# A small projection of 24 columns moved from column-tiled fp32 matmuls to full-width fp32r matmuls on split halves

## The edit

The small weights are split on GpSimd into two fp32r halves that lie side by side, 24 + 24 = 48 columns for each contraction tile (`ws_hl`). TensorE multiplies 128 columns from there (48 wanted, the others belong to following tiles and are not read) with the high and with the low half of the activations that the large projections use, which hold the norm's gain already; so the product with the gain is gone. The sum over the two halves of 24 rows is made by the later contractions, over 48 rows (`pick`) and 49 (`wlr_sb`, with the bias) instead of 120 and 128. `ws_hl` also takes the place of a tile that the gated-linear-attention stage used for itself. A constant of 128x64 replaces blocks of the identity, and VectorE copies it where it added two halves of the identity before.

```diff
-SM = 32
-SMALL_ROWS = P - 8
+SM = 2 * NSM
...
-        ws = sb("ws", [P, KT * SM])
-        halves = sb("halves", [P, 768], F32R)
+        ws_raw = sb("ws_raw", [P, KT * NSM])
+        ws_hl = sb("ws_hl", [P, KT * SM + P - SM], F32R)
...
-        wlr_sb = sb("wlr_sb", [P, HEADS * DK])
-        smT = sb("smT", [P, SEQ])
+        wlr_sb = sb("wlr_sb", [SM + 1, HEADS * DK])
+        smT = sb("smT", [SM + 1, SEQ])
...
             def small_weights(l):
-                each = ws[:, :].rearrange("p (k c) -> p k c", c=SM)
+                hl = ws_hl[:, 0:KT * SM].rearrange("p (k c) -> p k c", c=SM)
+                raw = ws_raw[:, :].rearrange("p (k c) -> p k c", c=NSM)
                 pool.wait_ge(ws_in, l * 16 + 16)
-                pool.wait_ge(norm_in, 16)
-                pool.tensor_tensor(each, each, pcol_all[:, l, 0:KT].unsqueeze(2).broadcast_to([P, KT, SM]), ALU.mult) \
-                    .then_inc(ws_ready, 1)
+                if l:
+                    pool.wait_ge(S_PE.sem, S_PE.at(l - 1, "small"))
+                    pool.wait_ge(A_PE.sem, A_PE.at(l - 1, f"{TILES-1}.cum"))
+                pool.tensor_tensor(hl[:, :, 0:NSM], raw, zeros[:, :].unsqueeze(2).broadcast_to([P, KT, NSM]),
+                                   ALU.add).then_inc(ws_hi_done, 1)
+                pool.wait_ge(ws_hi_done, l + 1)
+                pool.tensor_tensor(hl[:, :, NSM:SM], raw, hl[:, :, 0:NSM].bitcast(F32),
+                                   ALU.subtract).then_inc(ws_ready, 1)
...
-                for k in range(0, KT, 4):
-                    for i in range(4):
-                        rows = slice(SM * i, SM * i + SM)
-                        last = nc.tensor.matmul(mix[0][rows, :], ws[:, (k + i) * SM:(k + i) * SM + SM], xT[:, k + i],
-                                                start=(k == 0), stop=(k + 4 == KT))
+                    pe.wait_ge(zeros_done, 2)
+                for k in range(KT):
+                    c = slice(k * SM, k * SM + P)
+                    for i, a in enumerate((actT_hi, actT_lo)):
+                        last = nc.tensor.matmul(mix[0][:, :], ws_hl[:, c], a[:, k], start=(k == 0 and i == 0),
+                                                stop=(k == KT - 1 and i == 1))
                 last.then_inc(S_PE.sem, S_PE.one("small"))
...
-                                                    smT[0:SMALL_ROWS, t * P:t * P + P], pick, start=True, stop=True)
+                                                    smT[0:SM, t * P:t * P + P], pick, start=True, stop=True)
...
-                dve.tensor_tensor(smT[0:SMALL_ROWS, :], mix[0][0:SMALL_ROWS, :], rrow[0:SMALL_ROWS, :], ALU.mult).then_inc(*si("smT"))
+                dve.tensor_tensor(smT[0:SM, :], mix[0][0:SM, :], rrow[0:SM, :], ALU.mult).then_inc(*si("smT"))
...
-                        last = nc.tensor.matmul(p_out[js, r, ns], U["NT"][x][js, h, js], ident[js, js],
+                        last = nc.tensor.matmul(p_out[js, r, ns], U["NT"][x][js, h, js], ident_half[js, :],
...
-                    dve.tensor_tensor(X2_cols, ident[:, 0:CH].unsqueeze(1).broadcast_to([P, 8, CH]),
-                                      ident[:, CH:P].unsqueeze(1).broadcast_to([P, 8, CH]), ALU.add) \
-                        .then_inc(*gi(f"u{u}.xi"))
+                    dve.tensor_copy(X2_cols, ident_half.unsqueeze(1).broadcast_to([P, 8, CH])).then_inc(*gi(f"u{u}.xi"))
```

More of the change, by code:

```diff
@@ L255, in hybrid_trunk @@
         half = cf_sb[:, 1920:1922]
-        pick = cf_sb[0:SMALL_ROWS, 1922:1930]
+        pick = cf_sb[0:SM, 1922:1930]
+        ident_half = cf_sb[:, 1930:1994]
         m_x = [mask_sb[:, 128 * i:128 * i + 128] for i in range(LEVELS)]
@@ L303, in hybrid_trunk @@
                  QD=s13[:, 0:256], KI=s13[:, 256:512], KE=s13[:, 512:768],
-                 GH=halves[:, 0:256], GL=halves[:, 256:512], UPTO=halves[:, 512:640], AFTER=halves[:, 640:768],
+                 GH=ws_hl[:, 0:256], GL=ws_hl[:, 256:512], UPTO=ws_hl[:, 512:640], AFTER=ws_hl[:, 640:768],
                  QKT=s12[:, 1536:2048], GATE=unit(13, 3), SQO=gen[1], AT=gen[0],
@@ L332, in hybrid_trunk @@
         w_ready = sem("w_ready")
-        ws_ready = sem("ws_ready")
+        ws_hi_done, ws_ready = sem("ws_hi_done"), sem("ws_ready")
         ws_in = sem("ws_in")
@@ L425, in _ @@
                         sp.wait_ge(ws_ready, l + 1)
-                        if l:
-                            sp.wait_ge(S_PE.sem, S_PE.at(l - 1, "small"))
-                        sp.dma_start(ws[:, :], wsmall[l:l + 1].rearrange("a p n -> p (a n)")).then_inc(ws_in, 16)
+                        sp.dma_start(ws_raw[:, :], wsmall[l:l + 1].rearrange("a p n -> p (a n)")).then_inc(ws_in, 16)
         @block.gpsimd
@@ L435, in _ @@
             pool.memset(zeros[:, :], 0.0).then_inc(zeros_done, 1)
+            pool.memset(ws_hl[:, KT * SM:].bitcast(F32), 0.0).then_inc(zeros_done, 1)
+            pool.wait_ge(zeros_done, 2)
             def masks():
@@ L635, in gdn @@
                                 js = slice(CH * j, CH * j + CH)
-                                nc.tensor.matmul(end_fin[js, 4 * x + h], X2[js, n, r], ident[js, js],
+                                nc.tensor.matmul(end_fin[js, 4 * x + h], X2[js, n, r], ident_half[js, :],
                                                  start=True, stop=True)
@@ L1859, in constants @@
     f.append((s // CH == c[:, 0:2]).astype(np.float32))
-    f.append((s % SM == RANK + c[:, 0:2 * HEADS]).astype(np.float32))
+    f.append(((s == RANK + c[:, 0:2 * HEADS]) | (s == NSM + RANK + c[:, 0:2 * HEADS])).astype(np.float32))
+    f.append((s % CH == c[:, 0:CH]).astype(np.float32))
     u = []
@@ L1883 @@
     sm = np.concatenate([win[..., OFF["alr"]:OFF["alr"] + RANK], win[..., OFF["dbeta"]:OFF["dbeta"] + 2 * HEADS]], -1)
-    wsmall = np.zeros((L, P, KT, SM), np.float32)
-    wsmall[..., 0:NSM] = sm.transpose(0, 2, 1, 3)
-    wsmall = wsmall.reshape(L, P, KT * SM)
+    wsmall = np.ascontiguousarray(sm.transpose(0, 2, 1, 3)).reshape(L, P, KT * NSM)
     pcol = np.zeros((L, P, NPC), np.float32)
@@ L1907 @@
     prow[:, PR["one_less"]] = [1.0 - i for i in init]
-    wlr = np.zeros((L, P, HEADS * DK), np.float32)
-    for i in range(0, P, SM):
-        wlr[:, i:i + RANK] = a["gla_w_lr2"]
-    wlr[:, SMALL_ROWS] = a["gla_b_lr2"]
+    none = np.zeros((L, 2 * HEADS, HEADS * DK), np.float32)
+    wlr = np.concatenate([a["gla_w_lr2"], none, a["gla_w_lr2"], none, a["gla_b_lr2"][:, None, :]], 1)
     cf, masks = constants()
```

## What the kernel has to compute

```python
def hybrid_layer(x, norm_g, w_in, w_out, ...):
    h = rms_norm(x, norm_g)                       # x: 512 tokens x 2048
    p = jnp.einsum('btd,dp->btp', h, w_in)
    (aq, ak, av, alr, az, bq, ..., dqkv, dbeta, da, dz) = jnp.split(p, offs, axis=-1)
    # the small columns: alr (16), dbeta (4), da (4)
    ya = gla_mixer(aq, ak, av, alr, gla_w_lr2, gla_b_lr2, gla_norm_g) * jax.nn.silu(az)
    yb = swa_mixer(...) * jax.nn.silu(bz)
    yc = diff_mixer(...) * jax.nn.silu(cz)
    yd = gdn_mixer(dqkv, dbeta, da, gdn_conv_w, gdn_A_log, gdn_dt_bias, gdn_norm_g) * jax.nn.silu(dz)
    return x + jnp.einsum('btm,md->btd', jnp.concatenate([ya, yb, yc, yd], -1), w_out)

def gla_mixer(q, k, v, lr, w_lr2, b_lr2, norm_g):
    g = jax.nn.log_sigmoid((lr @ w_lr2 + b_lr2).astype(jnp.float32)) / GLA_GATE_NORM
    ...
def gdn_mixer(qkv, beta_raw, a_raw, conv_w, A_log, dt_bias, norm_g):
    beta = jax.nn.sigmoid(beta_raw)
    g = -jnp.exp(A_log) * jax.nn.softplus(a_raw + dt_bias)
    ...
```

## Baseline

| | before |
|---|---|
| device time, median of 3 | 1880.45 us (1880.24 to 1882.28) |
| profiled execution, its own time | 1882.28 us |
| its span in the profile | 1880.3 us |
| TensorE matmul busy | 1863.2 us, 99% of the span |
| TensorE weight load busy | 1522.3 us, 81% |
| VectorE / ScalarE / GpSimd busy | 718.9 / 496.3 / 919.8 us, 38 / 26 / 49% |
| granted TensorE clock, mean | 1.00 |
| chain that ended last | PE 49%, of it L516 42% |
| L913, 64 records | 7.3 us busy, two layers |

### Profiler output for the unedited kernel

How to read it: one execution, slowest core, us unless ns; L and a number is a source line. 1 busy time by engine, 2 the same in 40 slices (tenths; PEclk the granted TensorE clock), 3 DMA queues, 4 the chain that set the end, 5 groups by cost and what they waited for, 6 DMA issues and landing times. The chain is left out here.

```text
span 1880.3 us, 25569 instructions
## 1 busy us (share of the span) xinstructions
PE 1863.2 (99%) x10728; PEld 1522.3 (81%) x10728; DVE 718.9 (38%) x1202; ACT 496.3 (26%) x955; POOL 919.8 (49%) x865
## 2 busy tenths in 40 slices
PE   8999999999999999999999999999999999999999
PEld 6788888788888888778877887887888888887777
DVE  7557214123111353543534571141231214535442
ACT  6102114113222443322311021131132225433220
POOL 5565444445555544445555644444455455444444
PEclk9999999999999999999999999999999999999999
DMA  7565554555555556455776654445555565574556
GB/s 255 166 196 167 148 149 134 163 148 166 172 178 179 169 145 226 138 158 172 229 217 182 192 173 148 146 135 159 155 169 171 166 187 160 151 231 141 152 177 201
DMA packets 94146, 322.98 MB, mean 172 GB/s; under 512 B 10064, under 2 KB 10576, under 8 KB 94032
## 3 DMA queue, kind: packets, MB, share of 16 engines
q0 software_dynamic: 40320, 146.82, 27.2%
q1 hardware_dynamic: 43888, 155.73, 27.0%
q10 hardware_dynamic: 9824, 18.80, 2.8%
HBM read 312.92 MB, written 8.39 MB: 171 GB/s over the span
## 5 line engine op out<-in xcount | busy, mean ns | idle before, releaser
L477 POOL TENSOR_TENSOR w_lo<-w_raw,w_hi 128x512 fp32r<-128x512 f32 x576 | 759.9, 1320 | 684.4 <-DMA w_hi<-in_wstream 498.6
L516 PE MATMUL acc<-w_hi,actT_hi 128*128 128x512 f32 x1408 | 565.5, 402 | 1.1 <-ACT slots L991 1.1
L516 PE MATMUL acc<-w_hi,actT_lo 128*128 128x512 f32 x1408 | 549.5, 390 | 0.0
L516 PE MATMUL acc<-w_lo,actT_hi 128*128 128x512 f32 x1408 | 548.7, 390 | 0.0
L516 PE MATMUL acc<-actT_hi,w_hi 128*128 128x512 f32 x896 | 362.4, 404 | 10.7 <-DVE actT_lo L1389 7.9
L516 PE MATMUL acc<-actT_hi,w_lo 128*128 128x512 f32 x896 | 351.1, 392 | 0.0
L516 PE MATMUL acc<-actT_lo,w_hi 128*128 128x512 f32 x896 | 350.3, 391 | 0.0
L516 PEld LDWEIGHTS acc<-w_hi,actT_lo 128*128 128x128 f32 x1408 | 264.3, 188 | 56.7
L516 PEld LDWEIGHTS acc<-w_hi,actT_hi 128*128 128x128 f32 x1408 | 264.6, 188 | 56.1 <-issue 2.8
L516 PEld LDWEIGHTS acc<-w_lo,actT_hi 128*128 128x128 f32 x1408 | 264.8, 188 | 50.5
L457 POOL DMA_DIRECT2D w_hi<-in_wstream x280 | 159.1, 568 | 266.6 <-PE acc L516 257.4
(11 more groups left out here) (245 smaller groups left out, 1633.9 us busy)
## 6 DMA issues: line engine op xcount, KB each, us to landing
w_raw<-in_wstream SPq DMA_DIRECT2D x288, 512.0 KB, 4.5
w_hi<-in_wstream POOLq DMA_DIRECT2D x280, 512.0 KB, 3.9
out_x<-slots ACTq DMA_DIRECT2D x7, 1024.0 KB, 6.5
slots<-in_x ACTq DMA_DIRECT2D x1, 4096.0 KB, 20.9
slots<-out_x ACTq DMA_DIRECT2D x1, 4096.0 KB, 19.6
slots<-in_x SPq DMA_DIRECT2D x3, 1024.0 KB, 10.7
out_x<-slots ACTq DMA_DIRECT2D x4, 256.0 KB, 2.1
cf_sb<-in_cf ACTq DMA_DIRECT2D x1, 965.0 KB, 8.7
```

The source lines that it names most:

```text
L477: pool.tensor_tensor(w_lo[:, n % RING], w_raw[:, g % RAW, k], w_hi[:, g % HI, k].bitcast(F32), ALU.subtract).then_inc(w_ready, 1)
L516: last = nc.tensor.matmul(acc[b][:, :], lhsT, rhs, start=(k == 0 and i == 0), stop=(k == kts - 1 and i == 2))
```

## Forecast, written ahead of the run

TensorE, busy 99% of the span, was taken to bound the kernel. The small projection's +3.43 us a layer, +6.9 us for two, on 1880.45 us gave 1887.3 us, range 1885.4 to 1889.2.

## Measured

Run time went up by 0.53%.

The changed kernel takes 1891.53 us (median, 1890.14 to 1892.71) against 1881.32 us of the kernel before beside it: ratio 1.0053, 95% interval 1.0041 to 1.0065, that is +10.0 us (7.7 to 12.2). The forecast was +6.9 us, with a range that ended at 1889.2 us. It was counted from 1880.45 us; the kernel before came out at 1881.32 us this time, which is 0.9 us of the distance. Over all executions on record the medians are 1890.68 us (31 of the changed kernel, 1888.57 to 1897.41) and 1881.54 us (the 14 of the kernel before that were timed beside the experiments, 1877.54 to 1885.44), 9.1 us apart.

The account below looks back on a forecast made before the run.

Parts of the forecast that it names:

- What bounds the kernel: Whole run: TensorE bounds it, busy 99% of the span, its longest wait for GpSimd's low halves 1.1 us.
- The small projection: TensorE between large projections, each layer: 32 full-width fp32r matmuls at 0.225 us replace four side-by-side column groups, +3.43 us.
- The shorter contractions: The two smT products, over 48 and 49 rows: may switch the array's row tiling, a few tenths at most.
- The rest stays off the path: GpSimd's weight forming (+0.64 us), later smT, VectorE's inverse-start copy and the half-width identity should not delay TensorE.
- Hidden slack as the way to the other side: Next stages: slack lets only half the added time reach the end, 1883.9 us, within 0.2%; chance of same 0.11.

## Afterwards

### Why the prediction had the direction right and the size too small

**The main cause.** The change costs TensorE, which is busy 99% of the span, 10.95 us of its stream in two parts; the timed difference is +10.0 us (7.7 to 12.2), where +6.9 us was forecast. The larger part, 2 x 3.67 = 7.34 us, is the small projection: 16 fp32 matmuls a layer in four column groups side by side became 32 full-width fp32r matmuls one after another. The smaller part, 3.6 us, is a side effect of packing the result into 48 rows: the ten places in TensorE's stream that contract over 48 or 49 rows (eight products with `wlr_sb`, two groups with `pick`) cost 0.37 to 0.39 us (eight) and 0.29 us (two) more than with 128 or 120 rows.

**What bounds the kernel: right.** The argument was that TensorE hardly waits, so that each matmul added there reaches the end. In the traces the shift made at each place stays to the end of the run, apart from waits of 1 to 1.7 us elsewhere that come and go.

**The small projection: right, and 0.24 us a layer too small.** The forecast took 0.225 us for each fp32r matmul from its neighbours and got +3.43 us a layer; they come every 0.233 us, and it was +3.67 us. That 48 wanted columns of 128 cost the full stream was right. The reading that the four column groups of the kernel before run side by side was right too. With all 16 fp32 matmuls of a layer in one group, the stretch of 4.23 us became 14.51 us and the kernel 20.5 us slower (18.1 to 23.1); an fp32 record of 512 columns takes 0.43 us, and four side by side make that 0.11 us each, half of the 0.233 us of the fp32r matmul. The Trainium skill, "TensorEngine Tiling (Array Packing)", section "Theoretical Speedup", gives up to four times for a dimension of at most 32; the traces agree, with four records every 0.43 us in four groups against one in one group. "FP8 and Floating Point Precision" of the Trainium skill, section "TensorE Precision Notes", has true FP32 as four passes through the array; here one fp32 matmul is two records of 0.43 us, 0.86 us, which is 3.7 times an fp32r matmul, so the trace agrees nearly.

**The shorter contractions: the step that failed.** The forecast saw that 48 and 49 rows may switch the row tiling (the way in which the array's rows are divided), called it "a few tenths at most" and put nothing for it into the sum. It is a few tenths at each of ten places, 3.6 us together; without them the time would have been about 1887.9 us, inside the range. What was missed is the count: the profile before has the eight products with `wlr_sb` (16 records), each alone between full-height matmuls. Shown by three kernels. With only these contractions shortened in the old kernel it took 4.1 us more (2.3 to 6.2), and each product with its neighbours took 1.28 us instead of 0.89 us. With the new kernel's contractions padded with zero rows to 128 the 0.89 us came back, and the kernel was 6.6 us (3.9 to 9.0) over the old one instead of 10.0; these intervals overlap, so here the traces decide and not the times. With 65 rows the places were as with 128, so the price is a step between 49 and 65 rows and does not go by the row. The Trainium skill, "TensorEngine Tiling (Array Packing)", names row tiling under "Performance Considerations" for a contraction of at most 64 rows, and says under "Key Properties" that changing the tiling mode drains the engine. The traces agree in where the time goes: it is 0.32 us instead of 0.23 us from the last full matmul to the 49-row product, and 0.96 us instead of 0.66 us from the start of the product to the second full matmul behind it. The column-tiled small projection of the kernel before has the same edges as the 49-row product: 0.32 us ahead of it, and 0.34 us from the first full matmul behind it to the second. That the drain is the whole of the 0.38 us is argued, not shown: the mean record of the product itself also grew, from 379 to 428 ns.

**The rest stays off the path: right.** GpSimd's two passes take 2.24 us instead of 1.28 us, more than forecast, and TensorE's waits for its low halves are 1.4 us after and 2.0 us before. The VectorE operation that starts the inverses fell from 684 to 420 ns, and no step of TensorE's stream shows it.

**Hidden slack as the way to the other side: did not happen.** The forecast's strongest rival was that later stages would swallow half of the added time. With all small matmuls in one column group, 10.28 us more in each layer, 20.56 us in all, came out as 20.5 us (18.1 to 23.1): all of it within the interval, and far more than half. The profiled executions of the two kernels seem to say otherwise, being 7.4 us apart where the steps add to 10.95 us. But 1.5 us of the difference is one wait ahead of the gated-delta stage, which one kernel with the new small projection had twice and another not at all, and 1.5 us more is in waits near 950 us, which were as long as before or longer in the kernels with padded contractions. What sets these waits is open.

### What to carry to other kernels

Price a narrow projection by the time in which the array is held, not by its number format: four narrow fp32 matmuls in four column groups (0.43 us for four records, 0.86 us for four matmuls) beat the two fp32r matmuls for each contraction tile that replaced them (8 x 0.233 = 1.86 us for the same four contraction tiles). When a stream of full-height matmuls is the bound, count how often the change puts a contraction of fewer rows into it and multiply; where 48 rows would do, zero rows up to 65 cost TensorE nothing measurable and save 0.3 to 0.4 us at each place. And where runs differ by waits that wander, lay the two traces side by side record by record: a step of 0.38 us that repeats eight times is plain there and hard to see in the times.

### What the runs showed of the hardware that was not expected

- A step in the price of a contraction between 49 and 65 rows: an fp32 product of 256 columns with its neighbours takes 1.28 us at 49 rows and 0.89 us at 65 and at 128 rows.
- An fp32 record (half a matmul) of 512 columns with 32 weight columns takes 0.43 us alone, against 0.233 us for a whole fp32r matmul with 128 weight columns.
- Full-width fp32r matmuls kept to 0.233 us where two in a row took the same weights: the trace has a weight load for each, 0.19 us long, and using the same weights again saved nothing.
